# Router logits from raw residual rows, turned by halves, with the norm's scale folded into the router; the samples' scores in column groups

**Profiler page.** One profiled execution on the slowest core, in us unless ns is written; L12 is line 12 of the kernel. 1 busy time (PEld: TensorE's weight loads), 2 busy tenths in 40 slices (PEclk: granted clock), 3 DMA queues, 4 the chain that ended last, 5 costly groups with the idle time before them and its releaser, 6 DMA issues.

```text
span 1277.2 us, 22105 instructions
## 1 busy us (share of the span) xinstructions
PE 1126.3 (88%) x9299; PEld 779.2 (61%) x9299; DVE 493.4 (39%) x981; ACT 227.7 (18%) x414; POOL 110.8 (9%) x97
## 2 busy tenths in 40 slices
PE   7999989999899998999998998999777777777776
PEld 4888857777578787877883555555444334444432
DVE  5644441775456576534333454111111111111117
ACT  5000010244421111112111121222111111111100
POOL 0400000000000000000001221111111111111100
PEclk9999978999899999998999998999999999999998
DMA  9632122122121101233648358999999999999985
GB/s 349 218 132 99 67 89 65 53 73 60 49 71 42 52 28 38 76 105 121 244 137 329 132 202 313 416 420 424 422 422 423 425 422 425 425 424 421 424 341 203
DMA packets 54186, 293.15 MB, mean 230 GB/s; under 512 B 10060, under 2 KB 12174, under 8 KB 42571
## 3 DMA queue, kind: packets, MB, share of 16 engines
q1 hardware_dynamic: 48930, 283.56, 56.8%
q0 software_dynamic: 5184, 8.54, 1.8%
HBM read 277.12 MB, written 24.23 MB: 236 GB/s over the span
## 4 chain that ended last, share of the span: by engine, by line
PE 60%; DMA 29%; DVE 4%; issue 3%; ACT 2%; DVEq 1%; SPq 0%; POOLq 0%; ACTq 0%
PE psum L755 58%; DMA arena<-in_e_up 26%; PE psum L760 3%; DVE arena L1649 2%; ACT arena L1395 1%; DVE arena L1652 1%; DMA arena<-scratch_x,arena 1%; DMA scratch_x<-arena 1%; DMA arena<-in_w_mem_kv 0%; DMA arena<-in_w_in 0%; ACT arena L1426 0%; DMA scratch_ya<-arena 0%; DMA scratch_sv<-arena 0%; DVE arena L2374 0%; DVEq L2375 0%
## 5 line engine op out<-in xcount | busy, mean ns | idle before, releaser
L755 PE MATMUL psum<-arena 64*64 64x64 f32 (+11 forms) x8792 | 1062.6, 336 | 127.3 <-DMA arena<-in_e_gate 30.9
L755 PEld LDWEIGHTS psum<-arena 64*64 64x64 f32 (+4 forms) x8792 | 725.6, 151 | 440.1 <-issue 209.0
L1649 DVE TENSOR_TENSOR arena<-arena,psum 128x256 f32<-128x256 f32 (+5 forms) x204 | 101.8, 502 | 394.5 <-PE psum L755 264.7
L1395 ACT ACTIVATE arena<-psum 128x512 f32<-128x512 f32 (+11 forms) x130 | 76.6, 614 | 581.8 <-PE psum L755 373.3
L1649 DVE TENSOR_TENSOR arena<-arena 128x512 f32<-128x512 f32 (+16 forms) x197 | 145.8, 754 | 31.3 <-PE psum L755 10.2
L760 PE MATMUL psum<-arena 128*128 128x128 f32 (+5 forms) x507 | 73.4, 278 | 12.7 <-DVE arena L1649 3.3
L760 PEld LDWEIGHTS psum<-arena 128*128 128x128 f32 (+5 forms) x507 | 54.1, 145 | 46.2 <-issue 32.7
L1649 DVE TENSOR_TENSOR arena<-psum,arena 128x256 f32<-128x256 f32 (+4 forms) x88 | 47.8, 551 | 76.1 <-PE psum L755 75.6
L2306 DVE COPY arena<-arena 128x1 uint32 (+1 forms) x32 | 4.9, 154 | 151.5 <-PE psum L755 151.5
L2443 POOL DMA_INDIRECT arena<-scratch_x,arena x32 | 32.8, 1025 | 252.0 <-DVE arena L2297 242.5
L1623 ACT ACTIVATE arena<-psum 128x256 f32<-128x256 f32 x32 | 12.3, 385 | 222.2 <-PE psum L755 222.2
(11 more groups left out here) (121 smaller groups left out, 220.7 us busy)
## 6 DMA issues: line engine op xcount, KB each, us to landing
arena<-in_e_up SPq DMA_DIRECT2D x32, 2048.0 KB, 36.6
arena<-in_e_gate SPq DMA_DIRECT2D x30, 2048.0 KB, 35.9
arena<-in_e_down SPq DMA_DIRECT2D x19, 2048.0 KB, 37.1
arena<-in_e_down SPq DMA_DIRECT2D x45, 512.0 KB, 34.4
arena<-in_w_in SPq DMA_DIRECT2D x24, 512.0 KB, 4.3
arena<-in_w_in SPq DMA_DIRECT2D x11, 1024.0 KB, 4.9
scratch_gates<-arena SPq DMA_DIRECT2D x24, 260.0 KB, 4.3
arena<-scratch_gates SPq DMA_DIRECT2D x8, 780.0 KB, 4.8
```

The lines of the kernel that those rows point to most:

```text
L755: return pe.matmul(out, a, b, start=start, stop=stop)
L1395: return act.activation(out, a, ACT.Copy)
L1649: return v.tensor_tensor(out, a, b, op)
```

**Timings so far.**

| what | before |
|---|---|
| time, median of 3 runs | 1278.53 us |
| the profiled execution | 1279.12 us, span 1277.2 us |
| PE / PEld / DVE / ACT / POOL busy | 88% / 61% / 39% / 18% / 9% |
| chain that ended last, by engine | PE 60%, DMA 29%, DVE 4%, issue 3% |
| its DMA share | `e_up` weights 26% of the span |
| all DMA | 293 MB, mean 230 GB/s |
| 900 to 1200 us | 424 GB/s, PE busy 229.29 of 300 us |

**Reference program.**

```python
# samples: attention of 8 single rows over a cached window (128 keys) and 256 memory keys
s = jnp.einsum('bqhgd,bkhd->bhgqk', qb, kk) * HEAD_DIM ** -0.5     # 8 heads, 2 kv heads
s = jnp.einsum('bthd,bmhd->bhtm', qm, mk) * HEAD_DIM ** -0.5       # 4 memory heads
...
x  = layer_norm(ALPHA * x + merged @ w_o, ln1_g, ln1_b)
gl = x @ w_group + b_group                  # 4 groups, top 1
el = (x @ w_router + b_router)              # 32 experts, top 2 of the group's 8
...
y[rows of e] += gate * (silu(xb @ e_gate[e]) * (xb @ e_up[e])) @ e_down[e]
x  = layer_norm(ALPHA * x + y, ln2_g, ln2_b)
```

**Patch.**

- The samples' scores: sample b writes rows 64*(b%2) (window) or 32*(b%4) (memory) of the bank in place of summing all samples, zero-padded, into rows 0 to 63 or 0 to 31; softmax, turns and mixing follow on 128 rows.
- The router's weights are multiplied by the norm's gain once, their column sums (of gain and offset) come from one product with ones, and the logits are `rstd * (raw logits) + (nmr * gain sums + offset sums + bias)`, with nmr = -mean * rstd, so that raw residual rows are turned, half by half, between single products of the next half.
- ACT normalises after the turns; GpSimd applies gain and offset after ACT. The last tile is done in halves, and ACT's queue spills it.
- Routing scratch moves out of `E2o + EW`, and `eu[2]` (third expert's up weights) is asked for with the other early loads. The slot masks have 64 columns instead of 128, and each table product runs twice, in two column groups.
- Expert 0's gate product goes ahead of the overflow table.

```diff
-                mm(bank(4, P)[0:64, :], qW[:, b, :], kwinT[:, b, :], b == 0, b == B - 1)
+                mm(bank(4, P)[b % 2 * 64:b % 2 * 64 + 64, :], qW[:, b, :], kwinT[:, b, :], b < 2, b >= B - 2)
...
-                    last = mm(bank(5, NMEM)[0:32, :], mW[:, f * B + b, :], kmemT[:, b, f, :],
-                              f == 0 and b == 0, f == 1 and b == B - 1)
+                    last = mm(bank(5, NMEM)[b % 4 * 32:b % 4 * 32 + 32, :], mW[:, f * B + b, :], kmemT[:, b, f, :],
+                              f == 0 and b < 4, f == 1 and b >= 4)
...
-            def turn_normed(step):
+            def turn_rows_of(step, halves):
...
-                pe.wait_ge(s["ln_scaled"], Q + step + 1)
+                pe.wait_ge(s["h_used"], 2 * step + halves[-1] + 1)
...
+                for h in halves:
+                    for c in range(KD // 2):
+                        last = turn(bank(4 + c // 2, 2, 2, P)[:, h, c % 2, 0:n], x1[0:n, u, h * 512 + c:(h + 1) * 512:KD // 2])
...
+            pe.wait_ge(s["router_folded"], 1)
+            mm(bank(6, 2, NG + NE, off=Q * (NG + NE)), const("ones"), wsum).then_inc(s["router_folded"], 1)
...
+            h_products(1, 0, [])
+            turn_rows_of(0, (0, 1))
+            h_products(1, 1, [(1, lambda: logits(0, (0, 1))), (2, lambda: turn_rows_of(1, (0,))), (5, lambda: logits(1, (0,))),
+                              (6, lambda: rank_in_tile(0))])
+            for step in range(2, Q):
+                pe.wait_ge(s["h_used"], 2 * (step - 1))
+                h_products(step, 0, [(0, lambda: turn_rows_of(step - 1, (1,))), (2, lambda: logits(step - 1, (1,)))])
+                h_products(step, 1, [(1, lambda: turn_rows_of(step, (0,))), (2, lambda: rank_in_tile(step - 1)),
+                                     (4, lambda: logits(step, (0,)))])
             pads(bank(3, 2, NE))
             for step in range(Q - 2):
                 into_table(step)
+            turn_rows_of(Q - 1, (1,))
+            into_table(Q - 2)
+            logits(Q - 1, (1,))
             keep_warm(3)
-            turn_normed(Q - 1)
-            into_table(Q - 2)
-            logits(Q - 1)
-            keep_warm(2)
             rank_in_tile(Q - 1)
+            keep_warm(1)
...
-            keep_warm(4)
+            keep_warm(2)
             rows_step(0, 0, 0)
+            gate_step(0, 0, 0, first=True)
             pe.wait_ge(s["route_step"], 2)
...
-            gate_step(0, 0, 0, first=True)
             up_step(0, 0)
...
# SP queue
             sp.dma_start(eg[2][:, 3:8, :], wg[2][:, 3:8, :]).then_inc(s["ew2g_in"], 16)
+            sp.dma_start(eu[2], wu[2]).then_inc(s["ew2u_in"], 16)
             sp.wait_ge(s["logits_made"], Q)
...
-            spill_x1(Q - 1)
...
             sp.wait_ge(s["route_step"], 3)
-            sp.dma_start(eu[2], wu[2]).then_inc(s["ew2u_in"], 16)
...
# ACT, after the last tile is normalised
+            for h in range(2):
+                act.wait_ge(s["x_normed"], 2 * Q + h)
+                act.dma_start(X["x1"][t * P:t * P + P, h * 512:(h + 1) * 512], x1[:, t, h * 512:(h + 1) * 512]).then_inc(s["x1_spilled"], 16)
...
# DVE
+            tt(wb, wr, bc(lnT[:, 1, :], 2, NG + NE), ALU.mult)
+            tt(wr, wr, bc(lnT[:, 0, :], 2, NG + NE), ALU.mult)
+            v.drain()
+            v.tensor_reduce(wsum[:, 0, :], wr.rearrange("p c n -> p n c"), AX.X, ALU.add)
+            v.tensor_reduce(wsum[:, 1, :], wb.rearrange("p c n -> p n c"), AX.X, ALU.add).then_inc(s["router_folded"], 1)
...
-                for c in range(KD // 2):
-                    last = ts(x1T[:, (at + 1) % 2, c, 0:n], bank(4, KD, P)[:, c, 0:n], lnT[:, 0, c:c + 1], ALU.mult,
-                              lnT[:, 1, c:c + 1], ALU.add)
-                last.then_inc(s["x1T_ready"], 1)
+                c = slice(4 * h, 4 * h + 2)
+                v.tensor_copy(x1T[:, (at + 1) % 2, c, 0:n], bank(4, 2, 2, P)[:, h, :, 0:n]).then_inc(s["x1T_ready"], 1)
...
+                stt(lg, bank(6, Q, NG + NE)[0:n, t, :], rstd[0:n, t, :], ltile[0:n, :], ALU.mult, ALU.add)
```

More of the change, by code:

```diff
@@ L153 @@
 ew2g_in ew2u_in ew2d_in ew0g_in ew0u_in ew0d_in ew1g_in ew1u_in ew1d_in scat_a scat_b
-ovf_step pace gidx_ready ln2_in tile0_in tile1_in tile2_in tile3_in tile4_in
+ovf_step pace gidx_ready router_folded tile0_in tile1_in tile2_in tile3_in tile4_in
 """.split()
@@ L290, in build @@
         sM = view(Fo + 2176, 2, P)
-        sWT = view(Fo + 2432, 64)
-        sMT = view(Fo + 2496, 2, 32)
+        sWT = view(Fo + 2432, P)
+        sMT = view(Fo + 2560, 2, P)
         sg = view(Zo, NJ, N)
@@ L355, in build @@
         wr = view(MGo + 2 * MGW + 4096, KD, NG + NE)
+        wb = view(ZSo + 4160 + 512, KD, NG + NE)
         assert MGo + 2 * MGW + 4096 + KD * (NG + NE) <= 53200
@@ L365, in build, with scratch_at @@
         E2o = Zo + 5120 + EW + F2
-        R0 = [ZSo + 4160]
+        R0 = [0, 0]
+        def scratch_at(lo, hi):
+            R0[:] = lo, hi
         def R(*dims):
@@ L370, in R @@
             R0[0] += int(np.prod(dims))
-            assert R0[0] <= ZSo + SF * N
+            assert R0[0] <= R0[1]
             return v
         T5 = NT + 1
-        SK = R(2, T5, P)
-        LG = R(T5, NG + NE)
+        scratch_at(C0 + CAT["cos"][0], C0 + CAT["sel8"][0])
+        SK = R(2, T5, SB)
+        wsum = R(2, NG + NE)
+        lsum, lbias, ltile = R(NG + NE), R(NG + NE), R(NG + NE)
         g1, i1 = R(1), R(1)
@@ L379, in build @@
         top_i = R(8)
+        scratch_at(E2o + 2 * EW, KKo)
+        LG = R(T5, NG + NE)
+        Osum = R(T5, NE)
+        ranked = R(2, NE)
+        VB = R(T5, 2, 2, NE)
+        scratch_at(Fo + 3 * EW + 2 * D2 + D, 53200)
         OH = R(2, T5, NE)
-        Osum = R(T5, NE)
         earlier = R(T5 + 1, NE)
-        ranked = R(2, NE)
         rr = R(2, T5, 1)
-        VB = R(T5, 2, 2, NE)
-        assert R0[0] <= ZSo + SF * N
-        R0[0] = E2o + EW
+        scratch_at(Fo + 3 * EW, Fo + 3 * EW + 2 * D2)
+        SKx = R(2, T5, SB)
+        VX = R(2, 2, T5, XB)
+        scratch_at(E2o + 2 * EW, KKo)
         q10, s10, b10, m10 = R(2, T5, 1), R(2, T5, 1), R(2, T5, 1), R(2, T5, 1)
@@ L659, in spill_x1, with fourth_gate @@
                 if step == 1:
-                    sp.dma_start(ed3[0], wd[3][:, 0, :]).then_inc(s["fourth_in"], 16)
+                    sp.dma_start(ed3[0], wd[3][:, 0, :]).then_inc(s["fourth_ln2_in"], 16)
                 if step >= 2:
-                    c = slice(2 * (t - 1), 2 * t)
-                    sp.dma_start(eg3[:, c, :], wg[3][:, c, :]).then_inc(s["fourth_in"], 16)
+                    fourth_gate(t - 1)
+            def fourth_gate(t):
+                c = slice(2 * t, 2 * t + 2)
+                sp.dma_start(eg3[:, c, :], wg[3][:, c, :]).then_inc(s["fourth_ln2_in"], 16)
             for step in range(Q - 1):
                 spill_x1(step)
+            sp.wait_ge(s["x1_spilled"], 16 * (Q - 1))
+            fourth_gate(NT - 2)
             sp.wait_ge(s["h_made"], 2 * Q - 1)
@@ L748, in _ @@
             sp.wait_ge(s["out_done"], 16 * (17 + Q))
[L749 removed]
+            sp.wait_ge(s["x1_spilled"], 16 * (Q + 1))
         @block.tensor
@@ L883, in _ @@
             pe.wait_ge(s["sk_prob"], 1)
-            turn(bank(4, 64), sW[0:64, :])
+            turn(bank(4, P), sW)
             for t in range(2):
-                last = turn(bank(5, 2, 32)[:, t, :], sM[0:32, t, :])
+                last = turn(bank(5, 2, P)[:, t, :], sM[:, t, :])
             last.then_inc(s["sk_pT_made"], 1)
@@ L1185, in _, with logits @@
             pe.wait_ge(s["out_in"], 96)
-            def logits(step):
+            def logits(step, halves):
                 u = tile_at(1, step)
[L1188 to L1191, removed]
-            def turn_normed(step):
+                pe.wait_ge(s["x1T_ready"], 4 * step + 2 * halves[-1] + 2)
+                for h in halves:
+                    for c in range(h * KD // 2, (h + 1) * KD // 2):
+                        last = mm(bank(6, Q, NG + NE)[0:rows(u), u, :], x1T[:, (step + 1) % 2, c, 0:rows(u)], wr[:, c, :], c == 0, c == KD - 1)
+                if h == 1:
+                    last.then_inc(s["logits_made"], 1)
+            def turn_rows_of(step, halves):
                 u = tile_at(1, step)
                 n = rows(u)
-                pe.wait_ge(s["ln_scaled"], Q + step + 1)
+                pe.wait_ge(s["h_used"], 2 * step + halves[-1] + 1)
                 if step:
[L1198 to L1201, removed]
+                    pe.wait_ge(s["x1T_ready"], 4 * step + 2 * halves[0] - 2)
+                for h in halves:
+                    for c in range(KD // 2):
+                        last = turn(bank(4 + c // 2, 2, 2, P)[:, h, c % 2, 0:n], x1[0:n, u, h * 512 + c:(h + 1) * 512:KD // 2])
+                last.then_inc(s["x1_turned"], len(halves))
             def rank_in_tile(step):
@@ L1213, in pads, with both @@
                 return mm(out, const("sel8t")[:, 0:P], const("padcol").unsqueeze(2).to_broadcast(list(out.shape)), True, False)
```

(128 more changed lines are left out.)

45 lines of the change are left out of this document (19 added, 26 removed).

**Predicted.** The prediction took TensorE to bound the chain up to the last expert weights and the weight stream to end the kernel: 1278.5 - 5.8 (scores) - 2.5 (earlier expert 0) = 1270.2 us, between 1264.5 and 1275.5.

**After the run.** Run time went up by 1.3%.

The changed kernel took 1294.16 us (median of 4 runs, 1287.04 to 1295.64) against 1278.43 us before: a ratio of 1.0127 with a 95% interval of 1.0097 to 1.0156. It is slower by about 16 us; 1270.2 us had been forecast.

The account below looks back on a forecast made before the run.

Parts of the forecast that it names:

- TensorE is busy through the output products ... these cancel: Router stage: number of products unchanged; about 2 us more DVE work offset by dropping the 2.3 us wait on the norm.
- the strongest way to a slower kernel: Whole kernel: column groups not overlapping, router folding delaying TensorE, slow half spills; about 1282 us; any slower result given 0.04.
- the fold on TensorE's path: Slower case, router stage: DVE's 2 us of multiplying router weights by the gain delays TensorE's first product.
- a later expert 0: Slower case, after the output products: half spills crawl beside the weights and hold the first expert back by 3 us.
- the failing column groups: Slower case, samples' scores: column groups of 32 do not overlap four deep.
- The fold: Router stage: multiplying router weights by the gain costs DVE about 2 us, cancelled by turning raw rows without a 2.3 us wait.
- expert 0 to start 1 to 3 us earlier: Behind the output products: earlier buffer release narrows the gap in the weight stream, counted as 2.5 us saved.
- the stream ran full except between 775 and 785 us: Weight stream, said to end the kernel: 154 and 164 GB/s in place of 406 there, about 6 us lost.
- The scores: Samples' scores: two column groups halve the 1.73 us of weight loads, four quarter the 6.62 us; 5.8 us saved.
- the forecast of 5.8 us at the end: Kernel end: the whole saving in the samples' scores (0.87 and about 5 us) was expected to reach it.

**Why the prediction was wrong.**

The forecast was 1270.2 us, 8 us faster; the kernel became 16 us slower.

**The main cause: GpSimd's work on the rows met DVE's choice of experts.** The change lets GpSimd apply gain and offset as soon as ACT has normalised a tile, which is when DVE starts to choose that tile's experts. Two of DVE's operations on 4 columns, 0.23 us each before, took 2.04 and 2.06 us, and ended within 0.03 us of GpSimd's operations on 1024 columns. The choice grew from 3.5 to 7.1 us, the next tile's residual stands behind it on DVE, and TensorE waited for that residual or for rows copied out of PSUM, 2.08 and 1.85 us at a time. With GpSimd held back until the experts were chosen, the output products took 83.4 us instead of 92.6 us, and the kernel was 0.8% slower than the kernel before (1285.9 us) instead of 1.3%. The converse holds too: the kernel before, with GpSimd's work moved into the choice and all else left, went from 1276.7 to 1293.6 us.

The Trainium skill says of this, in "SBUF — State Buffer", section "Who interferes with whom", that a DVE instruction with two SBUF inputs contends with a GpSimd instruction that reads SBUF, and one in a 2-port mode with any, that "Issue order, not op shape, decides who blocks", and that reductions and instructions with at most one SBUF input outside those modes are free. The trace agrees: the slow ones read SBUF alone and started second, while reductions (0.16 us) and a logit operation with an input in PSUM (0.24 us at 692.42 us) kept their time beside GpSimd. In which mode the slow one with a single SBUF input ran, no trace here shows.

**"TensorE is busy through the output products ... these cancel" is the step that failed.** The number of products did not change, but their run was full before only because DVE just kept up with it: the last choice but one ended at 753.70 us, and the residual behind it was due at 753.73. The prediction counted nothing for this stage. It moved DVE's choice and GpSimd's work, which in the old order did not meet, and did not ask what else runs at their new time. The products' stretch grew by 14.6 us, 9.2 us of it from the collision. Of what the prediction named as the strongest way to a slower kernel, the fold on TensorE's path and a later expert 0 came true and the failing column groups did not; the collision, the largest part, was not in it.

**The fold was mis-sized.** Its 2 us on DVE were forecast to be paid back by the raw rows' earlier turn. The earlier turn came: TensorE's 2.34 us wait ahead of it is gone. But TensorE waited 4.04 us instead of 1.61 us ahead of the first product and then ran at a mean of 0.66 of its clock for 5 us, for which nothing had been put down. With the product of the column sums moved behind the samples' products, the stretch was 4.2 us shorter. With that and the wait for GpSimd together, the kernel took 1277.4 us against 1276.7 us of the kernel before on the same chip.

**"expert 0 to start 1 to 3 us earlier" failed as well.** From the last product to expert 0's first turn took 27.5 us instead of 24.1 us. The second half of the last rows' spill, from ACT's queue, took 10.81 us where the whole spill had taken 7.94 us, and the gather 6.24 instead of 4.48 us. The early up weights have a part in it: with them asked for late again the spill took 8.07 us. TensorE had no work from 780 to 790 us, started at half clock, and expert 0's first products took 11.0 instead of 9.5 us. What the stream gained by 2 MB ahead it lost in a hole of 10 us at 1 to 3 GB/s. In all, this tail took 40.4 us in the change; in two profiles with the old code behind the last product it took 34.3 and 37.3 us, so 3 to 6 us are the change's. The half-sized spills and the fewer filler products (`keep_warm`) were not tried apart from the rest. The last tile's choice still meets GpSimd's work, also where the other four wait for it, and that was not tried without. The prediction's reading that the stream ran full except between 775 and 785 us also holds only from 755 us on: in the kernel before it moved 55 GB/s from 720 to 740 us and nothing from 740 to 750 us.

**The scores were right in size.** The two stretches of weight loads fell from 1.73 and 6.62 us to 0.85 and 1.46 us (0.87 and about 1.65 us forecast). With them as the only change, the stretch from the scores to behind the mixing shrank by 5 to 9 us. The kernel as a whole was 2.4 us faster with an interval of -6.1 to +1.4 us, so that the forecast of 5.8 us at the end is neither shown nor excluded. In that run's profile expert 0's products took 3 us longer, at a lower clock; whether the scores had a part in that is not shown.

**What to carry to other kernels.**

Before an operation is moved earlier, list what every other engine does at its new time; here two GpSimd operations of 2.4 us each made a small DVE operation on SBUF wait for their end, tile after tile, and one wait of GpSimd for the choice took back most of that. An engine that shows full is only as robust as the slack of the engine that feeds it: in the old order, a choice 3.5 us longer became a wait of 3.1 us. And here the early load of 2 MB moved the hole in the stream and did not fill it, as what came next had to wait for the routing and for expert 0 all the same.

**What was not expected of the hardware.**

- A DVE operation on 128x4 with its inputs in SBUF that started while GpSimd's operation ran ended with it: 2.04, 2.06 and 1.90 us instead of 0.23 us. Reductions (0.16 us), FIND_INDEX8 (0.18 us, on the last tile) and operations with a PSUM input (0.24 us) beside GpSimd were not slowed.
- A wait can cost more than its length on TensorE: after 3.1 us without work the granted clock was 0.50 over the next 5 us in one kernel, the lower of its two levels, and after 4.04 us a mean of 0.66 in another. After 1.61 us it stayed at 1.00. The length alone does not tell: of three waits of 1.84 to 1.85 us in the change, two left the clock at 1.00 and one was followed by a mean of 0.66 over 5 us.
